# Row scales sent through the slot search instead of through DRAM, and a mixer that begins by halves

## The chip, the cores and the metric

The kernel runs on one core of one Trainium2 chip. The metric is the time of one execution in microseconds (us) of the device; the median of three runs is compared. A profile of one execution gives, for each engine, what ran when: TensorE (PE; PEld is its weight load), VectorE (DVE), ScalarE (ACT), GpSimd (POOL) and the queue engine SyncE (SP), beside 16 DMA engines.

## The reference

Two layers over 512 tokens of 1024 features, then a last RMSNorm:

```
for l in range(DEPTH):                                  # 2
    h = rmsnorm(x, norm_mix[l])
    z = h @ w_in[l]                                     # 1024 -> 3328 columns, three mixers
    x = x + concat(hgrn2, retention, chunk_attention) @ w_out[l]
    h = rmsnorm(x, norm_ffn[l])
    x = x + hier_moe(h, ...)
return rmsnorm(x, norm_final)

def hier_moe(h):                                        # 4 groups of 8 experts, 1024 -> 512 -> 1024
    grp = argmax(h @ w_group);  p = softmax(h @ w_group)[grp]
    top2 of (h @ w_expert) inside the group; gates = softmax(top2) * p
    y[token] += gate * (silu(h @ w_gate[e]) * (h @ w_up[e])) @ w_down[e]
```

All values are 32-bit floats. An RMSNorm divides each token's row by the root of its mean square: one factor for each token, called its row scale here.

## The kernel before

**Stages.** After a short prologue each of the two layers runs through three blocks, one after the other, with a barrier of all engines between them (`restart`): `mixer_block`, `router_block`, `expert_block`. x stays in SBUF as four row tiles of 128 tokens. PSUM has eight banks: four for the big products (pz) and four for the rest (side).

**The mixer's start.** Each row tile of x is multiplied by its row scales into y: tiles 0 and 1 on VectorE (L1167), 2 and 3 on ScalarE (L870), which then loads its Silu table (L871). TensorE turns y into feature-major form (`turn_rows`, L444), eight fills of four 128x128 transposes, in the order tile 0 left half, tile 0 right half, tile 1 left half, and so on; each fill is one side bank, so the fifth waits until the first was read. ScalarE casts each fill to a_hi (`hi_rows`, L717) and VectorE stores the rest as a_lo (`lo_rows`, L912): a 32-bit product is made of three matmuls in a shorter format (high by high, high by low, low by high). The weights are split the same way, one feature block (kt) at a time, by `split` (ScalarE L733, VectorE L921), two units ahead of TensorE. `unit(g, kt)` (L471) is the matmul work of column group g with feature block kt. The first unit waits until all eight fills were read. The weights of group 0 arrive as two loads, kt 0 to 3 (L384) and kt 4 to 7 (L385).

**Router.** Logits come from x without the row scale, since a positive factor for each row leaves the order of the experts alone; VectorE finds the top entries, and applies the scale only to the arguments of the two softmaxes. VectorE's chain is a row of small steps, most of which wait for the one before (`link`). `one` holds a one-hot row for each token and choice; TensorE counts with it the tokens ahead of each token at its expert (L1236, L1239), and VectorE makes rank (the slot of each token at its expert) and at (token number times one-hot). The x rows were written to DRAM (x_rows, `T["rows"]`) by SP as the mixer ended (L403), eight stores of 256 KB. A row there has 1024 values and a tail of 16, TAIL, all equal to the row scale, which ScalarE's queue stores once VectorE has it (L1250). SP first loads a 4 KB weight row (L1224), then issues seven expert weight pieces of 1 MB (L1365), and then waits for that load and all nine stores (L1228); the barrier follows.

**Experts.** There are 32 experts, 64 slots each, worked as 16 pairs. Weights come as 192 pieces of 1 MB into 18 places, in a fixed order on SP's queue (L1365): eight before the router, seven in it, three once the first gather has landed, and each further one as soon as a place is free. Ahead of the loop VectorE makes hit (L1681), TensorE searches with it: hit times at gives the token of each slot (L1545), from which VectorE makes idx; GpSimd gathers the 128 rows of the first pair from x_rows into xg (L1439). A second search (L1550) gives each slot its gate, as a high and a low part, from columns of at that VectorE fills (L1696, L1697). ScalarE scales the gathered rows (L1596) by the tail that came with them:

```
act.activation(xh[:], xg[:, 0:D], ACT.Copy, scale=xg[:, D:D + 1])
```

TensorE transposes them (L1506), VectorE multiplies by the norm's weight (L1633), and gate and up products (L1470), Silu (L1575), product (L1621), transposes (L1514), down product (L1483), and the split into y_hi and y_lo (L1586, L1657) follow. The way back to tokens is a matmul with a one-hot matrix, back (L1498), in eight pieces of 128 tokens by 512 columns, added to x by VectorE (L1641) while later experts run. For the last pair the eight pieces stand at the end: in the order tile 0 left, tile 0 right, tile 1 left, and so on. ScalarE squares each row tile for the next norm (L205) as soon as both its halves are added.

## Time and profile before

| | us |
|---|---|
| median of three runs | 1661.73 |
| lowest, highest | 1656.37, 1664.71 |
| the profiled execution's own time | 1663.76 |
| its span (first to last instruction) | 1662.0 |

| engine | busy us | share of the span |
|---|---|---|
| TensorE, matmuls | 1488.8 | 90% |
| TensorE, weight loads | 857.2 | 52% |
| VectorE | 752.5 | 45% |
| ScalarE | 469.8 | 28% |
| GpSimd | 48.2 | 3% |

The mean granted clock of TensorE is 0.952 of full speed, and DMA moves 278 GB/s on average. Times of the trace count from the start of the span. Matmuls are pipelined and their ends are modelled, so TensorE's busy time is above its work. The first layer's mixer begins near 19 us, its router near 323, its experts near 343; the second layer's near 836, 1146 and 1166.

### The profile page before, as it was taken

The page shows a single profiled execution, that of the slowest core. Times are in us where ns is not written, and L with a number is a line of the kernel's source. Part 1 is how long each engine was busy: PE and PEld are TensorE (multiplying, and loading weights), DVE is VectorE, ACT ScalarE, POOL GpSimd, SP SyncE. Part 2 cuts the span into 40 slices and gives each one's busy share as a digit, 9 for nine tenths or more (in the row PEclk, how much of TensorE's full clock was granted, in tenths as well). Part 3 has the DMA queues.
Part 4 walks back from the last instruction along what each step waited for, and adds up shares of the span by engine and source line. Part 5 has one row for each costly group of instructions (what it writes and reads, how often), then busy time and mean ns, then how long its engine had stood idle before and what let it go on. Part 6 is the DMA issues. An engine that isn't in the chain of part 4 may idle for free. (4 is left out here: it accounts for less than half of the span.)

```text
span 1662.0 us, 19836 instructions
## 1 busy us (share of the span) xinstructions
PE 1488.8 (90%) x7576; PEld 857.2 (52%) x7576; DVE 752.5 (45%) x1502; ACT 469.8 (28%) x846; POOL 48.2 (3%) x50
## 2 busy tenths in 40 slices
PE   4979999759999999999877899995799999999996
PEld 3759887624434433333366798874334443433432
DVE  3474557314444434334436645553234343433435
ACT  4533544311112111111244245433111111111112
POOL 1000000000000000000010000000000000000000
PEclk9989999969999999999988899998799999999998
DMA  6212116379999999999541121164799999999994
GB/s 219 95 39 71 44 52 248 124 286 420 419 419 419 419 420 418 419 419 420 223 172 39 39 76 41 56 272 178 294 420 419 419 419 418 419 419 419 419 420 182
DMA packets 88759, 462.61 MB, mean 278 GB/s; under 512 B 12240, under 2 KB 25296, under 8 KB 39376
## 3 DMA queue, kind: packets, MB, share of 16 engines
q1 hardware_dynamic: 82992, 452.64, 67.2%
q0 software_dynamic: 4608, 8.53, 1.4%
q8 instruction: 64, 1.05, 0.3%
q14 instruction: 39, 0.32, 0.1%
q10 hardware_dynamic: 1056, 0.07, 0.0%
HBM read 463.36 MB, written 6.36 MB: 283 GB/s over the span
## 5 line engine op out<-in xcount | busy, mean ns | idle before, releaser
L1641 DVE TENSOR_TENSOR x<-x,side 128x512 f32<-128x512 f32 x256 | 164.7, 684 | 272.5 <-PE side L1498 272.3
L1470 PE MATMUL pz<-arena,xs 128*64 128x512 f32 x1088 | 254.1, 611 | 11.4 <-DMA arena<-in_expert_w_up 8.6
L1470 PE MATMUL pz<-e_raw,xs 128*64 128x512 f32 x960 | 221.9, 604 | 16.6 <-DMA e_raw<-in_expert_w_up 16.6
L1586 ACT ACTIVATE y_hi<-pz,weight_of 64x512 fp32r<-64x512 f32 x128 | 87.4, 683 | 324.6 <-PE side L1498 222.6
L471 PE MATMUL pz<-w_hi,a_hi 128*128 128x384 f32 (+1 forms) x448 | 168.9, 377 | 3.7 <-ACT arena L782 1.7
L1483 PE MATMUL pz<-e_raw,hs 128*64 128x512 f32 x704 | 164.2, 598 | 1.2 <-DVE hs L1627 1.2
L1575 ACT ACTIVATE act_g<-pz 64x512 f32<-64x512 f32 x64 | 37.8, 590 | 449.8 <-PE pz L1470 449.8
L471 PE MATMUL pz<-w_hi,a_lo 128*128 128x384 f32 (+1 forms) x448 | 162.2, 362 | 0.0
L471 PE MATMUL pz<-w_lo,a_hi 128*128 128x384 f32 (+1 forms) x448 | 161.9, 361 | 0.0
L1470 PEld LDWEIGHTS pz<-arena,xs 128*64 128x64 f32 x1088 | 75.4, 140 | 149.2 <-issue 142.7
L921 DVE SCALAR_TENSOR_TENSOR w_lo<-raw,norm_w,w_hi 128x384 fp32r<-128x384 f32 (+1 forms) x128 | 81.4, 649 | 152.9 <-ACT w_hi L733 152.6
L1470 PEld LDWEIGHTS pz<-e_raw,xs 128*64 128x64 f32 x960 | 67.7, 138 | 142.8 <-issue 141.5
L1657 DVE SCALAR_TENSOR_TENSOR y_lo<-pz,weight_of,y_hi 64x512 fp32r<-64x512 f32 x128 | 95.9, 749 | 96.1 <-ACT y_hi L1586 94.0
L1498 PE MATMUL side<-y_hi,back 128*128 128x512 f32 x256 | 115.5, 451 | 5.1 <-DVE y_lo L1657 5.1
L1498 PEld LDWEIGHTS side<-y_hi,back 128*128 128x128 f32 x256 | 49.0, 191 | 110.5 <-issue 104.2
L1621 DVE TENSOR_TENSOR act_g<-act_g,pz 64x512 f32<-64x512 f32 x64 | 44.3, 692 | 135.5 <-ACT act_g L1575 134.5
L1498 PE MATMUL side<-y_lo,back 128*128 128x512 f32 x256 | 103.1, 403 | 0.0
L471 PEld LDWEIGHTS pz<-w_hi,a_hi 128*128 128x128 f32 x448 | 84.9, 189 | 26.8 <-issue 11.6
L733 ACT ACTIVATE w_hi<-raw,norm_w 128x384 fp32r<-128x384 f32 (+1 forms) x128 | 80.2, 640 | 62.7 <-PE pz L471 62.4
L1483 PEld LDWEIGHTS pz<-e_raw,hs 128*64 128x64 f32 x704 | 46.8, 136 | 87.2 <-issue 82.7
L471 PEld LDWEIGHTS pz<-w_hi,a_lo 128*128 128x128 f32 x448 | 84.8, 189 | 8.0
L471 PEld LDWEIGHTS pz<-w_lo,a_hi 128*128 128x128 f32 x448 | 84.9, 190 | 7.2
(252 smaller groups left out, 1676.7 us busy)
## 6 DMA issues: line engine op xcount, KB each, us to landing
e_raw<-in_expert_w_down SPq DMA_DIRECT2D x88, 1024.0 KB, 27.2
arena<-in_expert_w_gate SPq DMA_DIRECT2D x68, 1024.0 KB, 26.3
arena<-in_expert_w_up SPq DMA_DIRECT2D x68, 1024.0 KB, 27.0
e_raw<-in_expert_w_gate SPq DMA_DIRECT2D x60, 1024.0 KB, 26.7
e_raw<-in_expert_w_up SPq DMA_DIRECT2D x60, 1024.0 KB, 27.1
arena<-in_expert_w_down SPq DMA_DIRECT2D x40, 1024.0 KB, 27.3
raw<-in_w_in SPq DMA_DIRECT2D x12, 1536.0 KB, 6.8
raw<-in_w_out SPq DMA_DIRECT2D x4, 2048.0 KB, 7.7
```

The lines of the kernel that those rows point to most:

```text
L471: last = pe.matmul(out, a, b, start=(kt == 0 and n == 0), stop=(kt == KT - 1 and n == 2))
L733: act.activation(to, src, ACT.Copy, scale=norm_w[:, kt:kt + 1]).then_inc(sem["hi_split"], 1)
L921: dve.scalar_tensor_tensor(to, src, norm_w[:, kt:kt + 1], hi, ALU.mult, ALU.subtract).then_inc(sem["lo_split"], 1)
L1470: last = pe.matmul(gu[e_par][CAP * w:CAP * w + CAP, :], xs[:, kt, CAP * e_par:CAP * e_par + CAP], source[w][:, 512 * k:512 * k + 512], sta ...
L1483: last = pe.matmul(yp[CAP * c:CAP * c + CAP, :], hs[:, f, :], source[:, D * k + 512 * c:D * k + 512 * c + 512], start=(f == 0), stop=(f == ...
L1498: last = pe.matmul(sum_of(q, i), back[:, P * t:P * t + P], y[:, 512 * c:512 * c + 512], start=(n == 0), stop=(n == 1))
L1575: act.activation(act_g[CAP:P, :], gu[e % 2][0:CAP, :], ACT.Silu).then_inc(sem["silu_done"], 1)
L1586: act.activation(y_hi[CAP * par:CAP * par + CAP, 512 * c:512 * c + 512], yp[rows, :], ACT.Copy, scale=weight_of[rows, b:b + 1]).then_inc(s ...
L1621: dve.tensor_tensor(hid[CAP:P, :], act_g[CAP:P, :], gu[e_par][CAP:P, :], ALU.mult).then_inc(sem["hid_ready"], 1)
L1641: dve.tensor_tensor(to, to, sum_of(q, i), ALU.add).then_inc(sem["combined"], 1)
L1657: dve.scalar_tensor_tensor(y_lo[to], yp[rows, :], weight_of[rows, b:b + 1], y_hi[to], ALU.mult, ALU.subtract).then_inc(sem["y_lo_ready"], 1)
```

## The change

Three edits. First, x_rows has no tail any more and the store of the scales is gone. The scales stay in SBUF (row_scale); VectorE splits them into a high and a low part and writes two more column groups into at, and the second search of the expert block is 128 columns wide instead of 64, so that each slot gets its row scale beside its gate. VectorE adds the parts and arranges them by pair (scale_of), and ScalarE's first scaling waits for that (scales_found) instead of for the search. In the router the steps for the scale move behind the one-hot rows. `one` becomes a 16-bit tile, and some small tiles move to the end of the arena. Second, the mixer begins by halves: all four left halves, two weight splits, all four right halves; three row tiles are scaled on VectorE and one on ScalarE, the Silu table is loaded at unit 3, and TensorE waits for the left halves at feature block 0 and for the right ones at block 4. Third, the last pair of experts is sent back by halves as well: all left halves, then all right ones, the left ones as soon as the low part's first half is there.

```
 def turn_rows(i):                        # hi_rows and lo_rows alike
-    t, half = i // 2, i % 2
+    t, half = i % TT, i // TT
...
 def unit(g, kt):
...
+    if g == 0 and kt % (KT // 2) == 0:
+        for i in range(TT):
+            was_read(pe, ("hT", TT * (kt // (KT // 2)) + i))
     pe.wait_ge(sem["lo_split"], u + 1)
...
 for i in range(2 * TT):                  # TensorE
-    if i < TT:
-        pe.wait_ge(sem["xn_ready"], i // 2 + 1)
-    else:
-        pe.wait_ge(sem["xn_late"], i // 2 - 1)
+    if i < TT - 1:
+        pe.wait_ge(sem["xn_ready"], i + 1)
+    elif i == TT - 1:
+        pe.wait_ge(sem["xn_late"], 1)
     turn_rows(i)
-for i in range(2 * TT):
-    was_read(pe, ("hT", i))
...
-for t in (2, 3):                         # ScalarE
-    act.activation(y[:, t, :], x[:, t, :], ACT.Copy, scale=T["scale"][:, t:t + 1]).then_inc(sem["xn_late"], 1)
-act.preload_act_table(ACT.Silu)
-for i in range(2 * TT):
+act.activation(y[:, TT - 1, :], x[:, TT - 1, :], ACT.Copy,
+               scale=T["scale"][:, TT - 1:TT]).then_inc(sem["xn_late"], 1)
+for i in range(TT):
     hi_rows(i)
 for u in range(AHEAD):
     split(u)
+for i in range(TT, 2 * TT):
+    hi_rows(i)
 for u in range(UNITS):
+    if u == 3:
+        act.preload_act_table(ACT.Silu)
...
-for t in (0, 1):                         # VectorE
+for t in range(TT - 1):
     dve.tensor_scalar(y[:, t, :], x[:, t, :], T["scale"][:, t:t + 1], None,
                       ALU.mult).then_inc(sem["xn_ready"], 1)
-for i in range(2 * TT):
+for i in range(TT):
     lo_rows(i)
 for u in range(AHEAD):
     split(u)
+for i in range(TT, 2 * TT):
+    lo_rows(i)
...
 # router_block
-    sp.wait_ge(sem["rows_stored"], 16 * (2 * TT + 1))
+    sp.wait_ge(sem["rows_stored"], 16 * 2 * TT)
...
-    act.wait_ge(sem["inverse_ready"], 1)
-    act.dma_start(T["rows"].rearrange("(t p) c -> p t c", p=P)[:, :, D:D + TAIL],
-                  scales[:]).then_inc(sem["rows_stored"], 16)
...
-    dve.wait_ge(sem["squares_done"], TT)          # ahead of the one-hot rows
-    link(dve.tensor_tensor(scale[:], squares[:, 0:TT], squares[:, TT:2 * TT], ALU.add))
-    dve.tensor_scalar(scale[:], scale[:], 1.0 / D, EPS, ALU.mult, ALU.add).then_inc(sem["mean_ready"], 1)
...
-    dve.wait_ge(sem["root_ready"], 1)
-    link(dve.reciprocal(scale[:], scale[:]))
-    dve.tensor_copy(scales[:], each(scale[:], TAIL)).then_inc(sem["inverse_ready"], 1)
...
     dve.tensor_tensor(both[:], ov[:, :, 0, :], ov[:, :, 1, :], ALU.add).then_inc(sem["both_ready"], 1)
-    dve.wait_ge(sem["inverse_ready"], 1)
+    dve.wait_ge(sem["squares_done"], TT)
+    link(dve.tensor_tensor(scale[:], squares[:, 0:TT], squares[:, TT:2 * TT], ALU.add))
+    dve.tensor_scalar(scale[:], scale[:], 1.0 / D, EPS, ALU.mult, ALU.add).then_inc(sem["mean_ready"], 1)
...
+    dve.wait_ge(sem["counted"], 1)
+    link(dve.tensor_copy(cumr[:].rearrange("p t e -> p (t e)"), side[0][:, 0:TT * NE]))
+    dve.wait_ge(sem["root_ready"], 1)
+    link(dve.reciprocal(scale[:], scale[:]))
     dve.tensor_tensor(pgrp[:], pgrp[:], each(scale[:], NG), ALU.mult).then_inc(sem["exp_args"], 1)
     dve.tensor_tensor(e2[:], e2[:], scale[:], ALU.mult).then_inc(sem["exp_args"], 1)
...
 # expert_block
+def tile_of(q, i):
+    return (i // 2, i % 2) if q < PAIRS - 1 else (i % TT, i // TT)
...
 def send_back(q, i):
+    t, c = tile_of(q, i)
     if i == 0:
         pe.wait_ge(sem["back_ready"], q + 1)
-        pe.wait_ge(sem["y_hi_ready"], 4 * q + 4)
-        pe.wait_ge(sem["y_lo_ready"], 4 * q + 4)
-    t, c = i // 2, i % 2
+    if i == 0 or (q == PAIRS - 1 and i == TT):
+        parts = 4 * q + (3 + c if q == PAIRS - 1 else 4)
+        pe.wait_ge(sem["y_hi_ready"], parts)
+        pe.wait_ge(sem["y_lo_ready"], parts)
...
-    last = pe.matmul(weights[:, 0:2 * NE], hit[:, n, :], T["at"][:, n, NE:3 * NE], start=(n == 0),
+    last = pe.matmul(weights[:, 0:4 * NE], hit[:, n, :], T["at"][:, n, NE:5 * NE], start=(n == 0),
                      stop=(n == 2 * TT - 1))
...
     if q == 0:
-        act.wait_ge(sem["weights_found"], 1)
+        act.wait_ge(sem["scales_found"], 1)
...
-    act.activation(xh[:], xg[:, 0:D], ACT.Copy, scale=xg[:, D:D + 1]).then_inc(sem["rows_scaled"], 1)
+    act.activation(xh[:], xg[:], ACT.Copy, scale=scale_of[:, q:q + 1]).then_inc(sem["rows_scaled"], 1)
...
 for t in range(TT):                      # squares at the end
-    act.wait_ge(sem["combined"], 8 * (PAIRS - 1) + 2 * t + 4)
+    act.wait_ge(sem["combined"], 8 * (PAIRS - 1) + t + 7)
     norm_square(act, T, t, spare[:, t, :], sem)
...
     dve.tensor_tensor(idx[:], token_of[:], empty[:], ALU.add).then_inc(sem["idx_ready"], 1)
+    link(dve.tensor_copy(scale_hi[:], T["row_scale"][:]))
+    link(dve.tensor_tensor(scale_lo[:], T["row_scale"][:], scale_hi[:], ALU.subtract))
+    for_slots(3 * NE, scale_hi[:])       # at columns = one * per-token value
+    for_slots(4 * NE, scale_lo[:])
     link(dve.tensor_reduce(psum_[:], pgrp[:], AX.X, ALU.add))
...
     dve.wait_ge(sem["weights_found"], 1)
+    link(dve.tensor_copy(scale_all[:], weights[:, 2 * NE:3 * NE]))
+    link(dve.tensor_tensor(scale_all[:], scale_all[:], weights[:, 3 * NE:4 * NE], ALU.add))
+    halves_of = scale_all[:].rearrange("p (e two) -> p two e", two=2)
+    dve.tensor_copy(scale_of[0:CAP, :], halves_of[0:CAP, 0, :])
+    dve.tensor_copy(scale_of[CAP:P, :], halves_of[CAP:P, 1, :]).then_inc(sem["scales_found"], 1)
     link(dve.tensor_copy(weight_of[:], weights[:, 0:NE]))
...
-T["rows"] = nc.dram_tensor("x_rows", [S, D + TAIL], F32, kind="Internal").ap()
+T["rows"] = nc.dram_tensor("x_rows", [S, D], F32, kind="Internal").ap()
```

## Rows read from the trace of the kernel before

**Rows 1.** Stretches: length, busy time (instructions) by engine, clock, DMA share, GB/s.
```profile
36.00:320.00 284.00, 265.38 (x1631) 224.54 (x1630) 150.14 (x316) 126.19 (x264) 2.82 (x2) 0.96 0.24 89
...
345.00:350.00 5.00, 1.99 (x11) 1.88 (x10) 2.60 (x13) 0.00 (x0) 1.14 (x1) 0.50 0.03 5
...
500.00:600.00 100.00, 100.00 (x460) 40.84 (x458) 43.95 (x74) 18.28 (x25) 3.97 (x4) 1.00 1.01 419
```

**Rows 2.** Waits of SP's queue: total us, times, longest us.
```profile
SPq L1228 <- DMA x_rows<-scales: 26.9, 2, 13.6
```

**Rows 3.** DMA issues, both layers: count, KB each, median us to landing.
```profile
x_rows<-scales ACTq DMA_DIRECT2D x1, 32.0 KB, 13.6
...
x_rows<-scales ACTq DMA_DIRECT2D x1, 32.0 KB, 14.1
...
e_raw<-in_expert_w_down SPq DMA_DIRECT2D x1, 1024.0 KB, 16.6
...
xg<-x_rows,idx POOLq DMA_INDIRECT x1, 4.6
...
xg<-x_rows,idx POOLq DMA_INDIRECT x1, 3.4
...
xg<-x_rows,idx POOLq DMA_INDIRECT x32, 8.5
```

**Rows 4.** Timeline, end of the routers: start us, us, what [idle before].
```profile
333.12 0.74 DVE L1310 TENSOR_SCALAR at<-one,const 128x64 fp32r<-128x64 f32 x4
...
327.43 0.44 ACTq L1250 DMA_DIRECT2D x_rows<-scales  x1
...
1149.83 0.38 ACTq L1250 DMA_DIRECT2D x_rows<-scales  x1
```

**Rows 5.** Timeline, start of the expert stage, both layers.
```profile
343.13 1.23 DVE L1681 TENSOR_TENSOR hit<-const,rank 128x1024 fp32r<-128x1024 f32 x1 [9.27 <-PEq L1767]
...
348.84 0.42 DVE L1697 TENSOR_TENSOR at<-one,gate_lo 128x256 fp32r<-128x256 f32 x1
351.26 0.19 DVE L1700 COPY weight_of<-side 128x32 f32<-128x32 f32 x1 [2.00 <-PE side L1550]
...
349.31 1.91 PE L1550 MATMUL side<-at,hit 128*128 128x64 f32 x8 [3.01 <-DVE at L1697]
...
348.06 1.14 POOL L1439 DMA_INDIRECT xg<-x_rows,idx  x1 [4.17 <-DVE idx L1687]
...
352.67 1.15 ACT L1596 ACTIVATE xh<-xg 128x1024 f32<-128x1024 f32 x1 [8.48 <-DMA xg<-x_rows,idx]
...
1165.82 1.23 DVE L1681 TENSOR_TENSOR hit<-const,rank 128x1024 fp32r<-128x1024 f32 x1 [9.55 <-PEq L1767]
...
1174.11 1.15 ACT L1596 ACTIVATE xh<-xg 128x1024 f32<-128x1024 f32 x1 [7.17 <-DMA xg<-x_rows,idx]
```

**Rows 6.** Timeline and DMA issues, the mixer's first weights, both layers.
```profile
19.55 0.41 SPq L384 DMA_DIRECT2D raw<-in_w_in  x1
...
raw<-in_w_in SPq DMA_DIRECT2D x1, 1024.0 KB, 5.6
...
26.84 2.56 ACT L733 ACTIVATE w_hi<-raw,norm_w 128x512 fp32r<-128x512 f32 x4
...
836.71 0.58 SPq L384 DMA_DIRECT2D raw<-in_w_in  x1
...
raw<-in_w_in SPq DMA_DIRECT2D x1, 1024.0 KB, 7.4
...
844.15 2.56 ACT L733 ACTIVATE w_hi<-raw,norm_w 128x512 fp32r<-128x512 f32 x4
```

**Rows 7.** Timeline, tail of layer 1's experts, VectorE and ScalarE.
```profile
820.36 1.53 DVE L1657 SCALAR_TENSOR_TENSOR y_lo<-pz,weight_of,y_hi 64x512 fp32r<-64x512 f32 x2 [2.13 <-ACT y_hi L1586]
...
825.51 3.27 DVE L1641 TENSOR_TENSOR x<-x,side 128x512 f32<-128x512 f32 x5 [0.17 <-PE side L1498]
...
828.82 1.06 ACT L205 ACTIVATE arena<-x 128x1024 f32<-128x1024 f32 x1
```

More of the change, by code:

```diff
@@ L713, in hi_rows @@
             def hi_rows(i):
-                t, half = i // 2, i % 2
+                t, half = i % TT, i // TT
                 src, _ = filled(act, ("hT", i))
@@ L906, in lo_rows @@
             def lo_rows(i):
-                t, half = i // 2, i % 2
+                t, half = i % TT, i // TT
                 src, free = filled(dve, ("hT", i))
@@ L1192, in router_block @@
 def router_block(nc, l, T, args, cst, sem):
-    x, side, scale, squares = T["x"], T["side"], T["scale"], T["half_squares"]
+    x, side, scale, squares = T["x"], T["side"], T["row_scale"], T["half_squares"]
     logits = side[3][:, 0:TT * N_ROUTER].rearrange("p (t n) -> p t n", t=TT)
@@ L1200, in router_block @@
         junk = sb("junk_r", [TT, 512])
-        scales = sb("scales", [TT, TAIL])
         lg = sb("lg", [TT, 8])
@@ L1246, in _ @@
                                accum_out=squares[:, TT + t:TT + t + 1]).then_inc(sem["squares_done"], 1)
-            norm_root(act, T, sem)
+            act.wait_ge(sem["mean_ready"], 1)
+            act.activation(scale[:], scale[:], ACT.Sqrt).then_inc(sem["root_ready"], 1)
             act.preload_act_table(ACT.Exp)
-            act.wait_ge(sem["inverse_ready"], 1)
-            act.dma_start(T["rows"].rearrange("(t p) c -> p t c", p=P)[:, :, D:D + TAIL],
-                          scales[:]).then_inc(sem["rows_stored"], 16)
             act.wait_ge(sem["exp_args"], 1)
@@ L1312, in _ @@
             link(last)
-ROUTER_SEMS = ["small", "inverse_ready", "both_ready", "counted",
+ROUTER_SEMS = ["small", "both_ready", "counted",
                "squares_done", "mean_ready", "root_ready", "exp_args", "exps", "dve_chain"]
@@ L1325 @@
 BEFORE = 15
-TAIL = 16
 def expert_weights(args):
@@ L1387, in sb @@
             return ctx.enter_context(nc.sbuf_tensor(name, [P] + shape, dt))
-        xg = sb("xg", [D + TAIL])
+        xg = sb("xg", [D])
         xs = sb("xs", [KT, P])
@@ L1400, in expert_block, with small @@
         back = sb("back", [S], F32R)
-        token_of = sb("token_of", [PAIRS])
-        empty = sb("empty", [PAIRS])
-        weight_of = sb("weight_of", [NE])
+        spare_at = [IN_ARENA * HALF_W]
+        def small(n):
+            spare_at[0] += n
+            return T["arena"][:, spare_at[0] - n:spare_at[0]]
+        token_of, empty, scale_of = small(PAIRS), small(PAIRS), small(PAIRS)
+        weight_of, scale_all = small(NE), small(NE)
+        scale_hi = sb("scale_hi", [TT], F32R)
+        scale_lo = sb("scale_lo", [TT])
         psum_ = sb("psum_", [TT])
@@ L1636, in add @@
             def add(q, i):
-                t, c = i // 2, i % 2
+                t, c = tile_of(q, i)
                 dve.wait_ge(sem["summed"], 8 * q + i + 1)
@@ L1687, in _, with for_slots @@
             dve.tensor_tensor(idx[:], token_of[:], empty[:], ALU.add).then_inc(sem["idx_ready"], 1)
+            def for_slots(first, per_token):
+                return dve.tensor_tensor(T["at"][:, :, first:first + NE].rearrange("p (t k) e -> p t k e", k=2),
+                                         one[:].rearrange("p (t k) e -> p t k e", k=2),
+                                         per_token.rearrange("p (t a b) -> p t a b", a=1, b=1
+                                                             ).broadcast_to([P, TT, 2, NE]), ALU.mult)
+            link(dve.tensor_copy(scale_hi[:], T["row_scale"][:]))
+            link(dve.tensor_tensor(scale_lo[:], T["row_scale"][:], scale_hi[:], ALU.subtract))
+            for_slots(3 * NE, scale_hi[:])
+            for_slots(4 * NE, scale_lo[:])
             link(dve.tensor_reduce(psum_[:], pgrp[:], AX.X, ALU.add))
@@ L1717, in _ @@
             norm_inverse(dve, T, sem)
-EXPERT_SEMS = (["used", "idx_ready", "rows_cleared", "xh_turned", "rows_scaled", "gates_ready", "weights_found", "gathered", "xs_ready", "hit_ready", "tokens_found",
+EXPERT_SEMS = (["used", "idx_ready", "rows_cleared", "xh_turned", "rows_scaled", "gates_ready", "weights_found", "scales_found", "gathered", "xs_ready", "hit_ready", "tokens_found",
                 "silu_done", "hid_ready", "hid_turned", "hs_ready", "y_hi_ready", "y_lo_ready", "back_ready",
@@ L1825, in trunk @@
             with nc.sbuf_tensor("e_raw", [P, SLOTS - IN_ARENA, HALF_W], F32) as T["e_raw"], \
-                    nc.sbuf_tensor("at", [P, 2 * TT, 3 * NE], F32R) as T["at"], \
+                    nc.sbuf_tensor("at", [P, 2 * TT, 5 * NE], F32R) as T["at"], \
+                    nc.sbuf_tensor("row_scale", [P, TT], F32) as T["row_scale"], \
                     nc.sbuf_tensor("rank", [P, TT, 2], F32) as T["rank"], \
-                    nc.sbuf_tensor("one", [P, 2 * TT, NE], F32) as T["one"], \
+                    nc.sbuf_tensor("one", [P, 2 * TT, NE], BF16) as T["one"], \
                     nc.sbuf_tensor("group_parts", [P, TT, NG], F32) as T["group_parts"], \
```

2 lines of the change are left out of this document (removed).

## The prediction

> **What bounds the kernel now.** I read the table of stretches first. In a stretch of the expert stage all 16 DMA engines are busy (share 1.01, 419 GB/s), and in the layer's mixer TensorE is busy 265.38 of 284.00 us while DMA stands at 0.24 [rows 1]. So each layer has two bounds, one after the other: TensorE in the mixer, and the stream of expert weights in the expert stage. Whatever starts that stream sooner, or lets fewer holes into it, moves the end of the stage by as much. One hole is plain: between 345 and 350 us DMA is busy 0.03 and TensorE runs at 1.2 GHz (clock 0.50) on a handful of instructions [rows 1].
>
> The list of waits says where it comes from: the queue SP waits 26.9 us in two waits, 13.6 the longest, for the store of the row scales [rows 2]. That store is small (32 KB) but lands 13.6 and 14.1 us after its issue, beside the seven weight pieces of the router stage, of which the last, issued with it, lands after 16.6 us [rows 3]. The order of time shows what stands still: VectorE's last instruction of the router is over at 333.12 + 0.74 = 333.86, the store lands at 327.43 + 13.6 = 341.03 [rows 3, 4], and only at 343.13 does VectorE begin the expert stage [rows 5]. Between lie some 2.1 us of barrier after the landing; in layer 2 it is 1149.83 + 14.1 = 1163.93 and then 1165.82, so 1.9 us [rows 3 to 5]. I take 2.0.
>
> **The router's wait.** The change drops the store, so SP waits only for the eight row stores and a 4 KB load issued before the weights. The next to be late is VectorE's chain. Two linked steps on 128x4 operands and a reciprocal and a copy leave it ahead of the count, and a reciprocal and two multiplies go in behind the count; at about 0.2 us for a linked small step (copy of 0.19 in [rows 5]) that is between -0.4 and +0.2, and I take -0.2. The mean and its root run while TensorE counts, so they cost nothing unless that cover goes, then 0.5. Layer 1's router then ends at 333.7 and the experts begin at 335.7 instead of 343.13: 7.4 us sooner. Layer 2 has the same order: its router ends 333.86 - 327.43 = 6.43 after the store's issue, at 1156.3, less 0.2, plus 2.0: 1158.1 instead of 1165.82, 7.7 us sooner.
>
> **What is late next: the first gather, or the scales.** ScalarE's first scaling of gathered rows begins at 352.67 and 1174.11, that is 9.5 and 8.3 us after VectorE's first instruction of the stage [rows 5]. It will now need two things.
>
> The gather is issued 348.06 - 343.13 = 4.93 us into the stage [rows 5], as before (the new VectorE work stands behind the indices): at 340.6 and 1163.0. Alone it lands after 4.6 and 3.4 us, beside the weight stream after 8.5 [rows 3]. Alone: 345.2 and 1166.4. But the router's weights are in flight until 327.43 + 16.6 = 344.0 (issued within 0.05 us of the store) and, by the same distance, 1166.4 [rows 3, 4]. SP issues nothing more until this gather has landed, so it can't be held longer than that: at most 344.0 + 4.6 = 348.6, and in layer 2 1166.4 + 3.4 = 1169.8. The last microseconds of a draining queue should cost less than a full one, so I take 346.0 and 1167.5.
>
> The same delay by a rule: the Trainium skill (DMA: Bandwidth & Descriptors, section Queues, rings and completion order) has each DMA engine take turns between queues a whole packet at a time, so a small transfer waits behind packets of a big one; this trace agrees, with the 32 KB store's 13.6 us and the gather's 8.5 against 4.6 [rows 3]. By it the first gather would come late in a full queue, which is the second rival below.
>
> The scales come by a new path. VectorE's gates were ready for TensorE's weight search at 349.31 - 343.13 = 6.18 [rows 5]. Ahead of them go a cast and a subtraction (0.2 each) and two products into at of the 0.42 us kind, which overlap to about 0.35 each [rows 5]: +1.1, so 7.3. The search has twice the columns, 128 for 64. Before, its result reached VectorE at 351.26 - 349.31 = 1.95 later. A bound from below is no change; from above, twice that. Eight weight loads of 128 columns are needed either way, so I stay near the lower: 2.0. Four small VectorE steps follow (0.8). Sum 7.3 + 2.0 + 0.8 = 10.1 into the stage: 345.8 and 1168.2. The scales and the gather meet within a microsecond: scaling begins at 346.0 and 1168.2, sooner by 6.7 and 5.9. All that follows (transposing, the first gate and up matmuls, the first freed slot, hence the saturated stream) hangs on it at an unchanged distance. **Stage terms: -6.7 and -5.9.** SP's next three pieces hang on the gather alone and come no later than this.
>
> The wider search and at's larger tile cost nothing later: they stand once a layer, in this path. The gathers lose 64 bytes in 4160, too little to count. weight_of and the rank step come 0.8 later under cover of the transposes.
>
> **The mixer's start.** ScalarE splits the first weights at 26.84 in layer 1, behind a table load and all eight row casts. The first half of the weights was issued at 19.55 and landed 5.6 later, at 25.15 [rows 6]. With the left half first, the load moved behind the first units and one row tile less on ScalarE, four casts are done about 23, so the split waits for the weights: 25.15 against 26.84, **-1.7**. In layer 2 the weights land at 836.71 + 7.4 = 844.1 and the split was at 844.15 [rows 6]: **-0.1**. VectorE's third row tile (about 0.7) and the four right-half casts then stand behind two splits, while TensorE works on the first two units; without this cover they would cost up to 4 us. TensorE rests longer between the transposes and the first unit, so a slow clock may eat the gain: bounds of the term +2 and -2.
>
> **The tail.** The last pair now adds left halves first, so its return matmuls need the low half only of the first 512 columns: 1.53 / 2, about 0.8 sooner [rows 7]. But no row tile is whole until the fifth of eight additions, and ScalarE's four squares then follow each other. Before, the last square began at 828.82, right at the last addition's end, 825.51 + 3.27 = 828.78 (five additions of 0.65) [rows 7]. The fifth ended 3 x 0.65 = 1.95 before that, at 826.8; now 0.8 sooner, 826.0. At 1.06 each the fourth square begins at 829.2 instead of 828.82: **+0.4** a layer, twice. From below -0.8 (the last addition alone decides), from above +1.0.
>
> **The sum**: -6.7 - 5.9 - 1.7 - 0.1 + 0.8 = -13.6. The profiled execution took 1663.76 us (span 1662.0), so 1650.2 in its terms; it lies 2.0 above the median of the runs, 1661.73, from which I get 1648.1. I say 1648.
>
> **Rivals.** *The gather is held by the weights* (chance 0.12): it lands a full 8.5 us after issue, at 349.1 and 1171.5, and the stage gains 3.5 and 2.6. With the rest (-1.0) that is -7.1, 1655. For it: every later gather needs that long. Against: the queue is nearly empty when it comes.
>
> *The scales are the new wait* (0.12): the wide search takes twice as long, so scaling begins at 347.8 and 1170.2. Gain 4.9 + 3.9 + 1.0 = 9.8, 1652. The store's wait would have been partly turned into a search's. For it: nothing here shows that search at 128 columns.
>
> *Slower* (0.05): TensorE's clock in the mixer. The mixer is bound by TensorE at a mean granted clock of 0.96 [rows 1]; its 265.38 us scale as 0.96 over the clock. If the longer rest ahead of the first unit, or the denser start, left the mixers at 0.936, they would lose 6.8 us each and the gain would be gone; at 0.92, 11.5 each, and the kernel would take about 1671. For it: where TensorE has little to do it is granted 0.50 [rows 1]. Against: at either level the rest differs by two or three microseconds out of 284. The Trainium skill (TensorE: Matmul & The Clock Gate, section HAM oscillation) describes kernels that fall to the low clock at each DMA wait; one rest a layer is not that.
>
> *The stream starts sooner but ends when it did* would need a hole inside the saturated part to fill; at share 1.01 there is none [rows 1].
>
> **Chances and range.** The forecast holds 0.71, with 1644 to 1652 as its own range (the scatter of the tail, the mixer's bounds, and the runs' own 1656.37 to 1664.71). 0.5% is 8.3 us, about what a measurement of this kernel tells from no change. Faster by more: the forecast, most of the second rival and a little of the first, 0.83; within: most of the first and part of the others, 0.12; slower 0.05. The range reaches to the first rival below the median: 1643 to 1656.
>
> **What would show it.** Right: SP has no long wait in the router, VectorE's idle ahead of the first step of the expert stage falls from some 9.3 us to about 2; the hole in DMA before the first gather shrinks from ten microseconds to three; the first scaling stands about 10 us into the stage; the first unit of layer 1 starts 1.7 sooner, of layer 2 hardly. Wrong: a gather landing 8 us after issue, a search of 4 us, or a saturated stretch longer than before.

## The result, and where the time went

Before and after, in runs on the same chip:

| | median us | runs | from, to |
|---|---|---|---|
| kernel before | 1662.41 | 4 | 1656.37, 1664.71 |
| changed kernel | 1641.36 | 4 | 1639.14, 1644.82 |

The ratio is 0.9877, with a 95% interval from 0.9854 to 0.9899, so the change saves 17 to 24 us. Forecast were 13.6 us and a range from 1643 to 1656: the direction was right, and the gain was larger than the range allowed. The profiled execution of the changed kernel took 1639.14 us (span 1637.4, mean granted clock 0.960 where it was 0.952).

I cut both profiles at the same instructions. The distances between these marks add up to the difference of the two spans, 24.6 us:

| from ... to | layer 1 before, after | layer 2 before, after | both |
|---|---|---|---|
| start of the layer to TensorE's first unit of the mixer | 28.68, 26.76 | 15.85, 14.35 | -3.4 |
| ... to VectorE's first step of the router (the remaining mixer) | 295.06, 293.65 | 300.28, 294.71 | -7.0 |
| ... to VectorE's first step of the experts | 19.39, 11.98 | 19.69, 11.76 | -15.3 |
| ... to the first scaling of gathered rows | 9.54, 10.71 | 8.29, 10.10 | +3.0 |
| ... to SP's first load into a freed place | 10.67, 10.04 | 11.25, 11.00 | -0.9 |
| ... to the last low part of the last pair | 457.02, 456.91 | 456.80, 456.67 | -0.2 |
| ... to the mean of the norm behind the experts | 9.64, 9.15 | 9.37, 9.14 | -0.7 |

**The router's wait is gone, and the scales come in time.** In SP's list of waits of the changed kernel (columns as in [rows 2]) the wait for the scales store has no line any more; SP's longest wait for a transfer around this place is now that for the gathered rows, ahead of the first freed places:

```profile
SPq L1365 <- DMA xg<-x_rows,idx: 19.6, 2, 10.5
```

The timeline of the changed kernel shows the way from the router's end to the first scaling, layer 1 and then the same steps of layer 2. It answers to [rows 4, 5]:

```profile
329.56 0.74 DVE L1311 TENSOR_SCALAR at<-one,const 128x64 fp32r<-128x64 bf16 x4
332.39 1.23 DVE L1695 TENSOR_TENSOR hit<-const,rank 128x1024 fp32r<-128x1024 f32 x1 [2.09 <-PEq L1797]
337.30 1.15 POOL L1451 DMA_INDIRECT xg<-x_rows,idx  x1 [4.17 <-DVE idx L1701]
339.12 0.42 DVE L1722 TENSOR_TENSOR at<-one,gate_lo 128x256 fp32r<-128x256 bf16 x1
339.59 1.97 PE L1564 MATMUL side<-at,hit 128*128 128x128 f32 x8 [4.03 <-DVE at L1722]
341.59 0.19 DVE L1725 COPY arena<-side 128x32 f32<-128x32 f32 x1 [2.06 <-PE side L1564]
342.22 0.17 DVE L1729 COPY arena<-arena 64x16 f32<-64x16 f32 x1
343.10 1.15 ACT L1610 ACTIVATE xh<-xg,arena 128x1024 f32<-128x1024 f32 x1 [9.64 <-DMA xg<-x_rows,idx]
...
1140.02 1.23 DVE L1695 TENSOR_TENSOR hit<-const,rank 128x1024 fp32r<-128x1024 f32 x1 [1.87 <-PEq L1797]
1150.12 1.15 ACT L1610 ACTIVATE xh<-xg,arena 128x1024 f32<-128x1024 f32 x1 [8.98 <-DVE arena L1729]
```

VectorE's idle time ahead of the first expert step fell from 9.27 to 2.09 us. TensorE's second search starts 339.59 - 332.39 = 7.20 us into the stage (forecast 7.3, before 6.18), the search with 128 columns takes 1.97 us where the one with 64 took 1.91 [rows 5], and the scales are ready at 342.22 + 0.17 = 342.39. ScalarE's scaling names the gather as what came last in layer 1 and the scales (the copy on L1729) in layer 2. So the two meet within a microsecond, as forecast. The two first gathers landed 5.8 and 4.5 us after issue, against 4.6 and 3.4 before [rows 3]:

```profile
xg<-x_rows,idx POOLq DMA_INDIRECT x1, 5.8
...
xg<-x_rows,idx POOLq DMA_INDIRECT x1, 4.5
```

**The hole in the stream is narrower, the stream itself as full as before.** Stretches of the changed kernel (columns as in [rows 1]): two stretches at the start of the expert stage, and one in its middle.

```profile
335.00:340.00 5.00, 0.97 (x5) 0.86 (x6) 3.55 (x17) 0.00 (x0) 1.15 (x1) 0.50 1.01 424
340.00:345.00 5.00, 2.25 (x12) 2.07 (x11) 1.26 (x7) 1.15 (x1) 0.00 (x0) 0.50 0.48 160
...
500.00:600.00 100.00, 100.00 (x460) 40.65 (x458) 45.51 (x78) 17.12 (x24) 2.97 (x3) 1.00 1.01 419
```

The 5 us with DMA busy 0.03 [rows 1] are not there; most of what is left of the hole is about half of 340 to 345. From the first freed place on, the expert stage takes 457 us in both kernels and both layers.

**The mixer starts sooner in both layers.** ScalarE's first split and TensorE's first unit, layer 1 and layer 2, in the changed kernel's timeline; it answers to [rows 6]:

```profile
25.11 1.33 ACT L734 ACTIVATE w_hi<-raw,norm_w 128x512 fp32r<-128x512 f32 x2 [1.07 <-DMA raw<-in_w_in]
26.76 0.47 PE L474 MATMUL pz<-a_hi,w_hi 128*128 128x512 f32 x1 [1.16 <-DVE w_lo L925]
...
831.89 1.33 ACT L734 ACTIVATE w_hi<-raw,norm_w 128x512 fp32r<-128x512 f32 x2 [1.39 <-DMA raw<-in_w_in]
833.55 0.47 PE L474 MATMUL pz<-a_hi,w_hi 128*128 128x512 f32 x1 [0.67 <-DVE w_lo L925]
```

In both layers the split now waits more than a microsecond for the weights to land; before, it stood behind the casts with no wait at all. Counted from ScalarE's first row tile of the layer, the first unit comes after 7.87 and 8.13 us instead of 9.87 and 9.88: -2.0 and -1.75. In layer 2 the first half of the weights landed 6.41 us after that row tile, where it was 8.14 before, though nothing in the change touches that load. Part of it is SP, which issued the load 0.01 us after the row tile where it was 0.74 before; the rest is the way from issue to landing, 6.4 us and not 7.4 [rows 6]. Layer 2 of the changed kernel, timeline and DMA issues:

```profile
825.43 0.49 SPq L384 DMA_DIRECT2D raw<-in_w_in  x1
...
raw<-in_w_in SPq DMA_DIRECT2D x1, 1024.0 KB, 6.4
```

The idle time in brackets behind the lines on the first units shows one thing more: TensorE rests 1.16 and 0.67 us ahead of the first unit, where it rested 2.37 us in both layers before. The transposes of the right halves now run in that time.

**The tail got shorter, not longer.** VectorE and ScalarE at the end of layer 1's experts, in the timelines of the changed kernel; it answers to [rows 7]:

```profile
810.05 1.53 DVE L1671 SCALAR_TENSOR_TENSOR y_lo<-pz,arena,y_hi 64x512 fp32r<-64x512 f32 x2 [2.13 <-ACT y_hi L1600]
811.79 4.87 DVE L1655 TENSOR_TENSOR x<-x,side 128x512 f32<-128x512 f32 x8 [0.21 <-PE side L1512]
814.90 1.06 ACT L205 ACTIVATE arena<-x 128x1024 f32<-128x1024 f32 x1 [2.88 <-DVE x L1655]
818.04 1.04 ACT L205 ACTIVATE arena<-x 128x1024 f32<-128x1024 f32 x1
819.20 0.17 DVE L218 TENSOR_SCALAR scale<-scale 128x4 f32<-128x4 f32 x1 [2.54 <-ACT arena L205]
```

The eight additions follow each other without a gap, 0.61 us each, and end 6.61 us after the low parts began; before, three of them waited for TensorE's return matmuls and the last ended after 8.42 us. The squares do run late, as forecast: the mean comes 2.54 us after the last addition instead of 1.22. Net, the mean comes 9.15 us after the low parts begin, not 9.64.

**The mixer behind its first unit varies by itself.** Its 7.0 us in the table go with the granted clock, and the clock differs between executions of the same code. Here are the mixers of layer 2, from the first unit on (window rows, columns as in [rows 1]): of the kernel before, and of the experiment that leaves the mixer as it was.

```profile
846.00:1146.00 300.00, 279.69 (x1678) 235.96 (x1678) 153.43 (x321) 129.22 (x270) 7.10 (x6) 0.95 0.25 91
```

```profile
837.00:1131.00 294.00, 273.40 (x1678) 231.35 (x1678) 154.36 (x323) 129.81 (x270) 7.10 (x6) 0.97 0.26 95
```

The same 1678 matmuls took 300 us at clock 0.95 and 294 us at 0.97. The changed kernel has both: 293.65 us in layer 1 of the execution above, and in another execution, of the experiment that repeats it, 298.33:

```profile
27.00:325.00 298.00, 277.80 (x1677) 234.44 (x1676) 155.54 (x327) 132.11 (x274) 7.10 (x6) 0.95 0.26 93
```

The clock records of the traces show what lies behind it. Each of the 28 mixers in the 14 profiled executions (all experiments below included) spends 17 to 34 us at the lower of the clock's two levels (1.2 GHz). But for the starts of four of them, all of that falls in the same two places, 52 to 103 us and 234 to 243 us after the first unit. In the first of these places TensorE waits for VectorE, in layer 1 of the changed kernel for up to 8.14 us at a time. The twenty mixers with 17 to 20.6 us at the lower level took 293.6 to 295.7 us, the eight with 27 to 34 us took 297.0 to 300.3.

So the two profiled executions may overstate the gain: without the 7.0 us it is 17.6, and the ratios of the two comparisons of the changed kernel say 20.4 and 18.1.

### The profile page after: what moved, and what is told of

Read it like the earlier page. It is cut to its first block and busy times, and to the rows that moved or that the text cites. A ratio compares the mean times of both kernels' runs of the same rounds, so it can differ in the third digit from the quotient of the medians.

```text
span 1637.4 us, 19842 instructions
## 1 busy us (share of the span) xinstructions
PE 1478.6 (90%) x7576; PEld 850.3 (52%) x7576; DVE 756.1 (46%) x1518; ACT 466.6 (29%) x844; POOL 48.2 (3%) x50
## 5 line engine op out<-in xcount | busy, mean ns | idle before, releaser
L1482 PE MATMUL pz<-e_raw,xs 128*64 128x512 f32 x960 | 221.9, 604 | 18.1 <-DMA e_raw<-in_expert_w_up 18.1
L1600 ACT ACTIVATE y_hi<-pz,arena 64x512 fp32r<-64x512 f32 x128 | 87.3, 682 | 324.7 <-PE side L1512 222.7
L1671 DVE SCALAR_TENSOR_TENSOR y_lo<-pz,arena,y_hi 64x512 fp32r<-64x512 f32 x128 | 96.0, 750 | 96.1 <-ACT y_hi L1600 94.1
```

The lines of the kernel that those rows point to most:

```text
L1482: last = pe.matmul(gu[e_par][CAP * w:CAP * w + CAP, :], xs[:, kt, CAP * e_par:CAP * e_par + CAP], source[w][:, 512 * k:512 * k + 512], sta ...
L1600: act.activation(y_hi[CAP * par:CAP * par + CAP, 512 * c:512 * c + 512], yp[rows, :], ACT.Copy, scale=weight_of[rows, b:b + 1]).then_inc(s ...
L1671: dve.scalar_tensor_tensor(y_lo[to], yp[rows, :], weight_of[rows, b:b + 1], y_hi[to], ALU.mult, ALU.subtract).then_inc(sem["y_lo_ready"], 1)
```

## The experiments

Ratios are to the kernel before on the same chip, with 95% intervals; 0.001 is 1.66 us.

### The parts alone, and all together

*Scales only.* The router's and the experts' part of the diff, without the mixer and without the tail:

```diff
-            sp.wait_ge(sem["rows_stored"], 16 * (2 * TT + 1))
+            sp.wait_ge(sem["rows_stored"], 16 * 2 * TT)
...
-                act.activation(xh[:], xg[:, 0:D], ACT.Copy, scale=xg[:, D:D + 1]).then_inc(sem["rows_scaled"], 1)
+                act.activation(xh[:], xg[:], ACT.Copy, scale=scale_of[:, q:q + 1]).then_inc(sem["rows_scaled"], 1)
```

> The kernel before with the scales sent through the search and nothing else. Prediction's terms: -6.7 and -5.9, so -12.6 us. Theory A (the edits' own terms add up and two of them were mis-sized): -12.5 to -13.5 here, since the changed profile shows -6.2 and -6.8 from the router's start to the first scaling. Theory B (the extra gain is the place where the slow stretches of TensorE's clock fall after any shift): more than that, -15 to -18, with the mixers ending sooner by some us although nothing in them was edited.

Measured: 0.9921 (0.9905 to 0.9936), 1648.04 us for 1661.81: -13.1 us. From the router's first step to the first scaling it needs 22.2 and 21.9 us instead of 28.9 and 28.0, so 6.7 and 6.1 sooner. The forecast terms, -6.7 and -5.9, hold by themselves.

*Halves only.* The mixer's part: left half first, the third row tile on VectorE, the table load behind the first units.

```diff
-                t, half = i // 2, i % 2
+                t, half = i % TT, i // TT
...
-            for t in (0, 1):
+            for t in range(TT - 1):
```

> The kernel before with the mixer's start by halves and nothing else. Prediction's terms: -1.7 and -0.1, so -1.8 us. Theory A: about -5, 1.9 in layer 1 and 3.4 in layer 2, because the first weights of layer 2 land sooner and the first unit there runs at 2.4 GHz. Theory B: -2 to -9, unlike from run to run.

Measured: 0.9964 (0.9951 to 0.9977), -6.0 us. The first units come 8.27 and 8.73 us after the first row tile, instead of 9.87 and 9.88: -1.6 and -1.15. In layer 2 the weights landed after 6.54 us, so here too there was more to gain than the 0.1 of the forecast. What the time shows beyond these 2.75 us, between 1 and 5.4 us by the interval, is not shown by a mark: its mixers behind the first unit were 1.3 and 5.0 us shorter than in the kernel before, but with 17 us each at the lower clock instead of 20.4 and 30.8, and that varies by itself.

*Tail only.* The order of the last pair's additions:

```diff
+    def tile_of(q, i):
+
+        return (i // 2, i % 2) if q < PAIRS - 1 else (i % TT, i // TT)
...
-                act.wait_ge(sem["combined"], 8 * (PAIRS - 1) + 2 * t + 4)
+                act.wait_ge(sem["combined"], 8 * (PAIRS - 1) + t + 7)
```

> The kernel before with only the last pair sent back by halves. Prediction: +0.4 a layer, +0.8 us. Theory A: -0.6 a layer, -1.2 us, because the return matmuls, started after a shorter rest, run at 2.4 GHz and the eight additions follow each other without a gap. Theory B: within 1 us of nothing, with a scatter like the kernel before.

Measured: 0.9998 (0.9979 to 1.0017), which tells neither +0.8 nor -0.7 from nothing. The profile does: 9.15 and 9.18 us from the last low parts to the mean, where kernels with the old order have 9.37 to 9.77. So -0.2 to -0.6 a layer.

*All together*, the changed kernel once more beside its parts:

> The changed kernel again, on the same chip as the three parts. Both theories: -17 to -24 us. Theory A: the three parts sum to it within 3 us. Theory B: they need not; a sum short of it by 5 us or more speaks for B.

Measured: 0.9891 (0.9876 to 0.9907), -18.1 us. The three parts add up to 13.1 + 6.0 + 0.3 = 19.4: they are independent within what the intervals can tell, and two thirds of the gain are the scales.

### Why the mixer started sooner in layer 2

The first theory: in layer 2 the table load at the head of ScalarE's work delays the landing of the first weights, and moving it freed them. The rival: the casts alone set the old start, and the landing varies by itself. A second question was whether TensorE's rest ahead of the first unit costs the mixer its clock.

*Table only.* The kernel before, the table load alone moved behind the first units:

```diff
-            act.preload_act_table(ACT.Silu)
             for i in range(2 * TT):
                 hi_rows(i)
...
+                if u == 3:
+                    act.preload_act_table(ACT.Silu)
```

> The kernel before with only ScalarE's Silu table load moved from the head of the mixer to unit 3. Theory 1 (at the head of layer 2 the table load holds up the first weights: they landed 7.6 to 8.9 us after ScalarE's first row tile where it stood there, 6.2 to 6.5 where it did not): the landing in layer 2 falls to 6.2 to 6.6, and the first unit starts 1.3 us sooner in both layers, -2.6 us in all. Rival (something else in the old order holds them up): the landing stays at 7.6 to 8.9, the first unit is sooner in layer 1 alone, -1.3 us. Prediction as recorded: the landing does not depend on it.

Measured: 0.9979 (0.9965 to 0.9994), -3.5 us (1.0 to 5.8). The first units come 9.65 and 9.10 us after the first row tile, -0.2 and -0.8, so these marks show 1.0 us of it. In layer 2 the weights landed after 7.0 us, between what the theory and the rival had said. A table load takes 1.28 us in these rows, but ScalarE's casts of all eight half tiles still wait for transposes and row tiles, so most of it was hidden.

*Halves, with the table load kept at the head*:

```diff
+            act.preload_act_table(ACT.Silu)
+            for i in range(TT):
+                hi_rows(i)
             for u in range(AHEAD):
                 split(u)
+            for i in range(TT, 2 * TT):
+                hi_rows(i)
```

> The mixer's start by halves with the table load left at the head of ScalarE's work, no other edit. Theory 1: the first weights of layer 2 land late again, 7.6 to 8.9 us after the first row tile, and the first unit of layer 2 starts no sooner than before (9.9 us after it), that of layer 1 some 1.5 to 1.9 sooner. Rival: both layers start 1.5 to 1.9 sooner, as without the table load there.

Measured: 0.9972 (0.996 to 0.9985). First units after 7.93 and 8.57 us, as soon as without the table load at the head. The first theory falls with it: in layer 2 the weights landed 6.85 us after the first row tile here, and 6.52 in the next experiment, both with the table load at the head, while other kernels with it have 7.59, 8.14 and 8.89, and kernels without it 5.71 to 7.22. The landing varies by more than 3 us in layer 2 between executions (in layer 1, in the same profiles, by 0.5), and the old order hid that behind casts that ended after 8.0 us whatever the landing was, unless it came later still. The table load may have a share in it that these few profiles can't separate.

*Warm.* The kernel before, with four unused matmuls on TensorE between the transposes and the first unit, to shorten its rest:

```diff
+            for n in range(4):
+                pe.matmul(pz[0][:], ident, y[:, n, 0:512], start=True, stop=True)
             for i in range(2 * TT):
                 was_read(pe, ("hT", i))
```

> The kernel before with four 128x512 matmuls on TensorE into a bank that nobody reads yet, between the transposes and the first unit, where it rested 2.4 us. Theory 2 (in layer 2 the rest drops the clock, and the first unit's matmuls at 1.2 GHz cost 1.7 us): the first unit of layer 2 runs at 2.4 GHz, the time from the first unit to the router falls from 300 to 294 or 298 us there, -1.7 us or more in all. Rival (the clock's slow stretches fall where they fall): no change within 2 us, slow stretches elsewhere.

Measured: 0.9997 (0.9978 to 1.0017). It did what it was to do to the clock at the start, but it also put off the first unit, which comes 10.39 and 10.80 us after the first row tile, 0.5 and 0.9 later than in the kernel before. So its time alone can't tell whether the better start is worth the 1.7 us expected of it. In the kernel before, the first 4 us of layer 2's mixer are granted 0.57; here 1.00 (window rows of the kernel before, then of this one):

```profile
846.00:850.00 4.00, 4.00 (x11) 3.14 (x12) 1.69 (x3) 0.71 (x2) 0.00 (x0) 0.57 1.04 386
```

```profile
850.00:854.00 4.00, 4.00 (x19) 3.30 (x18) 1.26 (x3) 0.72 (x1) 1.02 (x2) 1.00 1.04 398
```

Yet the mixers took 298.03 and 299.28 us from the first unit on, no less than others. A start at 2.4 GHz does not by itself keep the clock up later: these two mixers have 27.4 and 30.8 us at the lower level, all in the two places named above. The changed kernel is granted 1.00 at the same place, without any filler:

```profile
834.00:838.00 4.00, 4.00 (x20) 3.29 (x19) 4.00 (x8) 3.75 (x7) 1.42 (x2) 1.00 0.98 345
```

### Is it the wait, and is it the stream?

*Store back.* The changed kernel with the 32 KB store put back (nobody reads it) and SP waiting for it:

```diff
-            sp.wait_ge(sem["rows_stored"], 16 * 2 * TT)
+            sp.wait_ge(sem["rows_stored"], 16 * (2 * TT + 1))
...
+            act.wait_ge(sem["inverse_ready"], 1)
+            act.dma_start(T["tail"].rearrange("(t p) c -> p t c", p=P), scales[:]).then_inc(sem["rows_stored"], 16)
```

> The changed kernel with the 32 KB store of the scales put back (to a tensor that nobody reads) and SP's wait for it. The prediction's theory (that wait is what held the router's end): each layer's expert stage begins 7 to 9 us later again, +14 to +18 us against the changed kernel, so 1658 to 1663, near the kernel before. Rival (the search and the gather set the start anyway): less than +8 us.

Measured: 1.0019 (1.0001 to 1.0037), some 21 to 24 us above the changed kernel's two comparisons. From the router's first step to the first of the experts both layers take 22.88 us, 10.9 and 11.1 more than the changed kernel. That is more than the old store cost, and more than was expected, because it is issued later here, behind the count: 7.38 us after the router's first step, the old one 3.69. Its waits, its issue and VectorE's idle time ahead of the experts (three views of this kernel):

```profile
SPq L1234 <- DMA x_tail<-scales: 32.3, 2, 16.3
```

```profile
x_tail<-scales ACTq DMA_DIRECT2D x1, 32.0 KB, 13.4
```

```profile
345.27 1.22 DVE L1699 TENSOR_TENSOR hit<-const,rank 128x1024 fp32r<-128x1024 f32 x1 [12.87 <-PEq L1802]
```

The scales still reach the slots through the search here, so the barrier's wait for a small store beside the weights costs these microseconds, and nothing else that was edited does. The 13.4 us are the 13.6 and 14.1 of [rows 3] again. They fit what the Trainium skill (DMA: Bandwidth & Descriptors, section Queues, rings and completion order) says of DMA engines that serve their queues in turn, a packet at a time.

*Fewer ahead.* If the stage's gain is worth what it is because the weights' stream starts sooner, holding loads back must cost. The changed kernel with four pieces instead of seven loaded ahead in the router stage:

```diff
-BEFORE = 15
+BEFORE = 12
```

> The changed kernel with four instead of seven weight pieces issued in the router stage, the other three after the first gather. Theory of the stage (the weight stream bounds it, and what counts is the hole in it before the first gather lands): the gather lands alone after 3.4 to 4.6 us instead of 4.5 to 5.8, the first scaling comes hardly sooner because the scales come no sooner, and the stream, idle for 7.5 us more, ends that much later: +13 to +15 us for both layers. Rival (what counts is when the first expert's matmuls can begin): 0 to -1 us.

Measured: 0.9931 (0.9905 to 0.9957), 7 to 9 us above the changed kernel's two comparisons; 13 to 15 were expected by the stream, 0 to -1 by the rival that the loads ahead only get in the way. The first scaling stands where it stood (10.1 us into the stage, both layers), and the gather lands after 4.2 and 3.5 us instead of 5.8 and 4.5. The hole at the start is wider (window rows of this kernel):

```profile
340.00:345.00 5.00, 0.97 (x5) 0.86 (x5) 3.55 (x17) 0.00 (x0) 1.14 (x1) 0.50 0.16 44
...
360.00:365.00 5.00, 5.00 (x25) 1.49 (x21) 0.69 (x1) 1.74 (x2) 0.87 (x1) 1.00 1.01 421
```

From the first freed place to the last low part it takes 461.1 and 460.3 us, 4.2 and 3.6 more than with seven pieces. So the stream carries the time, but three pieces of 1 MB held back cost some 4 us a layer and not the 7.5 that they need at 419 GB/s. A part is caught up in the hole that is left ahead of the first freed place: from the stage's start to there DMA moves 4.8 and 5.0 MB in this kernel and 7.3 and 7.0 MB in the changed one, so 2.4 and 2.0 MB of the three pieces are missing there, and not all of them.

### What the profile of the change points to

Two waits were left in it: the split of the first weights waits for their landing, and the first square waits 2.88 us for the fifth addition.

*Quarter.* The changed kernel; the first 1 MB load is issued as two, and the first two splits wait for the first of them alone:

```diff
-                    sp.dma_start(raw[:, 0, 0:KT // 2, 0:width], src[:, 0:KT // 2, :]).then_inc(sem["raw_half"], 16)
+                    sp.dma_start(raw[:, 0, 0:2, 0:width], src[:, 0:2, :]).then_inc(sem["raw_quarter"], 16)
+                    sp.dma_start(raw[:, 0, 2:KT // 2, 0:width], src[:, 2:KT // 2, :]).then_inc(sem["raw_half"], 16)
```

> The changed kernel with the first half of the first weights loaded in two pieces of 512 KB, so that the first two splits wait for the first piece only. If the landing of the first weights sets the first unit in both layers: it starts 1.0 us sooner in layer 1 and up to 1.4 in layer 2 (then ScalarE's four casts are the last to come), and all of it is kept, -2 us or more, 1642 to 1644. Rival (the extra gain of the changed mixer has nothing to do with its start): the first unit moves and the end does not, or no move.

Measured: 0.9867 (0.9843 to 0.9891). The first units come 6.75 and 6.98 us after the first row tile, 1.1 sooner than in the changed kernel. Whether all of that is kept to the end, the intervals don't tell.

*Tail mixed.* The changed kernel, with an order of the last additions that completes row tiles early but still begins with two left halves:

```diff
+LAST_ORDER = [(0, 0), (1, 0), (0, 1), (1, 1), (2, 0), (2, 1), (3, 0), (3, 1)]
...
-                act.wait_ge(sem["combined"], 8 * (PAIRS - 1) + t + 7)
+                act.wait_ge(sem["combined"], 8 * (PAIRS - 1) + 2 + (3, 4, 6, 8)[t])
```

> The changed kernel with another order at the end of the last pair: left halves of tiles 0 and 1, their right halves, then tiles 2 and 3 whole. The four squares then follow the third, fourth, sixth and eighth addition instead of the fifth to the eighth. From the last low part to the mean: 9.15 us in each layer with the change; theory: 6.6 for the additions and 1.25 for one square, so 7.9, -1.3 a layer and -2.5 in all. Rival (the right halves come late, TensorE has to wait for their low part): no gain.

Measured: 0.9871 (0.9846 to 0.9897). The mean comes 7.96 us after the last low parts begin in both layers, instead of 9.15 and 9.14.

*Both*:

> Both of these edits on the changed kernel: the sum of the two, about -5 us against it, 1639 to 1641, and 1.2 to 1.5% below the kernel before.

Measured: 0.9855 (0.983 to 0.988), 1637.35 us (1635.51 to 1641.03): the lowest of all, some 24 us under the kernel before. The timeline of this kernel shows layer 1's first split with no wait for the load, and the mean at the end of layer 1 with a shorter wait:

```profile
24.07 1.33 ACT L737 ACTIVATE w_hi<-raw,norm_w 128x512 fp32r<-128x512 f32 x2
...
817.90 0.17 DVE L218 TENSOR_SCALAR scale<-scale 128x4 f32<-128x4 f32 x1 [1.35 <-ACT arena L205]
```

The changed kernel did not run in the same comparison, and its intervals touch those of these three. That they are faster than it rests on the marks (1.1 and 1.2 us a layer), not on the times.

## The prediction, step by step

**The router's wait: right.** 7.4 and 7.9 us were taken off the way from the router's first step to the experts', 7.4 and 7.7 forecast; the barrier behind it is 2.1 and 1.9 us, 2.0 taken.

**What is late next: right, and by the right amount.** Gather and scales meet within a microsecond, 10.7 and 10.1 us into the stage (10.3 and 10.1 forecast). The first gather was held by the weights for about a microsecond and not for the four of the rival (the first in the list of rivals, once called the second): 5.8 and 4.5 us, never near 8.5. The rival that the wide search takes twice as long is refuted: 1.97 us for 1.91. Together the stage gave 6.2 and 6.1 us, 6.7 and 5.9 forecast, and 13.1 by time when done alone.

**The mixer's start, layer 2: this step failed.** "In layer 2 the weights land at 836.71 + 7.4 = 844.1 and the split was at 844.15: -0.1" took one landing from one execution for a fixed floor. In layer 2 the same load landed anywhere from 5.7 to 8.9 us after the first row tile; that of the trace was among the late ones, and it met the end of the casts by chance. With the casts out of the way the start follows the landing, so a term put at next to nothing was -1.75 in the profiled execution, and -0.9 to -2.4 over the six kernels that have this start (first units 8.97 to 7.50 us after the first row tile, 9.88 before). Layer 1, with its steady landing, gave -2.0 for -1.7. And 9.88 is the early end of the old start: in *tail only*, where the weights landed after 8.89 us, the first unit of layer 2 came after 10.62.

The same step had TensorE's rest ahead of the first unit the wrong way round. It was to grow and to put the clock at risk; with the right halves' transposes in it, it shrank. In the eight mixers with the old start (without *warm*) it is 2.36 to 3.11 us, and three of them begin at the lower clock; in 16 of the 18 with the new start it is 1.43 or less, and none of these begins so. Of the other two, at 2.14 and 2.55 us, the second does. Such a start cost some 1.4 us in layer 2 of the kernel before, an estimate: seven of its first matmuls came 0.43 us apart instead of 0.23.

**The tail: the sign failed.** The first addition did come about 0.8 us sooner, and the squares did bunch behind the fifth. But the working moved the old additions by 0.8 us as they stood, three of them stretched by waits for TensorE. In the trace of before the return matmuls fell to 0.63 us each behind a rest of 2.55 us; behind the rest of 1.76 us that the change leaves they stayed at 0.39, in the timeline of layer 1 (kernel before, then changed kernel):

```profile
822.15 0.47 PE L1498 MATMUL side<-y_hi,back 128*128 128x512 f32 x1 [2.55 <-DVE y_lo L1657]
...
822.72 0.63 PE L1498 MATMUL side<-y_hi,back 128*128 128x512 f32 x1
```

```profile
811.05 0.47 PE L1512 MATMUL side<-y_hi,back 128*128 128x512 f32 x1 [1.76 <-DVE y_lo L1671]
...
811.59 0.39 PE L1512 MATMUL side<-y_hi,back 128*128 128x512 f32 x1
```

The granted clock of the 4 us from the first of them on is 0.57 before and 1.00 with the change. It is the same everywhere: each of the 12 tails with the old order has a rest of 2.55 us and a stretch of such slow matmuls, and none of the 16 with the new order, at rests of 1.76 to 1.79 us, has one. So the additions ran back to back, and the term was -0.5 and -0.2 instead of +0.4 twice.

**The sum.** With measured terms it is -6.2 - 6.1 - 2.0 - 1.75 - 0.7 = -16.8 instead of -13.6. That lies inside the second comparison (-15.4 to -20.6 us) and at the edge of the first (-16.8 to -24.3). The two failed steps, the start of layer 2's mixer (-1.75 for -0.1) and the tail (-0.7 for +0.8), make the difference of 3.2 us. What is missing to the measured gain, 1 to 4 us, stays open. Slow starts and late landings in executions that were not profiled may be part of it. The mixer behind its first unit has room for it, but gives no clear sign of it: its length was 294.1 to 300.3 us in eight mixers with the old start, 296.1 on average, and 293.6 to 298.3 in eighteen with the new, 295.1 on average, and the time at the lower clock was 21.8 and 21.2 us on average, with a scatter from 17 to 34. The rival of a mixer slowed by the clock is refuted as an effect of this change, since no kernel with the edit has a mixer longer than the longest without it; its price was sized rightly, for 6 us is what such a mixer costs when it happens by itself. The range took its lower bound from the forecast's own small terms and left no room for that scatter in the layer's longest stage.

## What to carry to other kernels

A barrier that waits for a small store pays for all the large loads queued beside it; sending the same values along a path that already runs on the engines (here some columns more in a search product) took 13 us off. The wider product itself cost 0.06 us, and scaling stands 1.2 and 1.8 us later in the stage. When a change uncovers a transfer, take its landing from several executions, or both layers of one, before calling it the new floor. When a sequence is moved earlier, work out again which of its steps were waiting: gaps don't move with it.

## What the runs showed of the hardware

A search of eight matmuls takes 1.97 us with 128 columns and 1.91 with 64, at granted clock 0.50. A 1 MB load issued at the start of the mixer took 5.4 to 7.9 us from issue to landing in layer 2 and 5.3 to 5.8 in layer 1, by the same instructions in twelve profiled executions. The granted clock of the 294 us mixer differs between executions of one code enough to move its length by 6 us (0.97 against 0.95, or 17 against 31 us at 1.2 GHz), which is more than most single edits here are worth. And a rest of 2.55 us ahead of the 16 return matmuls was followed by a stretch at 1.2 GHz in 12 of 12 tails, one of 1.76 to 1.79 us in none of 16.
